# A semaphore for each finished accumulator: VectorE reads a projection's banks one by one

**Trace summary.** The page is one execution under the profiler, slowest core; times in us unless marked ns, Lnnn a source line. Parts: engine busy times, 40 slices in busy tenths (PEclk is TensorE's granted clock), DMA queues, the critical chain, the costliest instruction groups (busy, mean ns, idle before and its releaser), DMA issues. The chain is left out here.

```text
span 2611.0 us, 44240 instructions
## 1 busy us (share of the span) xinstructions
PE 2572.2 (99%) x16889; PEld 2493.1 (95%) x16889; DVE 1364.4 (52%) x2095; ACT 981.2 (38%) x1274; POOL 171.4 (7%) x338
## 2 busy tenths in 40 slices
PE   7999999999999999999999999999999999999998
PEld 5989898998999999999999999999999999999998
DVE  5455454647554555544544546755554554545545
ACT  4332323235432333333423335543333333433335
POOL 1000000002060000000000003200000000000002
PEclk9999999999999999999999999999999999999998
DMA  4637373553544444444444444344444444444443
GB/s 133 198 113 250 107 234 119 180 192 121 197 142 142 145 140 133 152 145 140 138 147 140 141 127 142 122 148 148 153 147 151 150 146 147 146 156 146 153 135 102
DMA packets 224708, 389.65 MB, mean 149 GB/s; under 512 B 25830, under 2 KB 53046, under 8 KB 223966
## 3 DMA queue, kind: packets, MB, share of 16 engines
q1 hardware_dynamic: 213925, 367.26, 44.2%
q10 hardware_dynamic: 10584, 19.67, 2.1%
HBM read 363.86 MB, written 23.43 MB: 148 GB/s over the span
## 5 line engine op out<-in xcount | busy, mean ns | idle before, releaser
L1075 DVE TENSOR_TENSOR w_lo<-w_raw,w_hi 128x1024 fp32r<-128x1024 f32 x664 | 814.6, 1232 | 988.2 <-ACT w_hi L817 985.6
L817 ACT ACTIVATE w_hi<-w_raw 128x1024 fp32r<-128x1024 f32 x664 | 699.8, 1058 | 1368.4 <-PE bank L434 1338.8
L432 PE MATMUL bank<-xh,w_hi 128*128 128x336 f32 (+2 forms) x3584 | 1133.1, 316 | 0.2 <-DVE w_lo L1075 0.2
L433 PE MATMUL bank<-xl,w_hi 128*128 128x336 f32 (+2 forms) x3584 | 1125.1, 314 | 0.0
L434 PE MATMUL bank<-xh,w_lo 128*128 128x336 f32 (+2 forms) x3584 | 1123.5, 313 | 0.0
L432 PEld LDWEIGHTS bank<-xh,w_hi 128*128 128x128 f32 x3584 | 673.1, 188 | 16.8 <-issue 15.0
L433 PEld LDWEIGHTS bank<-xl,w_hi 128*128 128x128 f32 x3584 | 674.2, 188 | 1.2 <-issue 1.0
L434 PEld LDWEIGHTS bank<-xh,w_lo 128*128 128x128 f32 x3584 | 674.9, 188 | 0.0
L432 PE MATMUL bank<-hh,w_hi 128*128 128x336 f32 (+1 forms) x1632 | 513.7, 315 | 4.5 <-issue 4.5
L433 PE MATMUL bank<-hl,w_hi 128*128 128x336 f32 (+1 forms) x1632 | 511.9, 314 | 0.0
L434 PE MATMUL bank<-hh,w_lo 128*128 128x336 f32 (+1 forms) x1632 | 511.8, 314 | 0.0
(11 more groups left out here) (266 smaller groups left out, 1046.6 us busy)
## 6 DMA issues: line engine op xcount, KB each, us to landing
w_raw<-in_w_up SPq DMA_DIRECT2D x640, 256.0 KB, 2.8
w_raw<-in_w_down SPq DMA_DIRECT2D x336, 256.0 KB, 3.4
w_raw<-in_w_mlstm_in SPq DMA_DIRECT2D x192, 256.0 KB, 3.4
area<-in_state_mlstm_C SPq DMA_DIRECT2D x32, 512.0 KB, 8.0
w_raw<-in_w_mlstm_out SPq DMA_DIRECT2D x64, 256.0 KB, 3.2
out_C_sample<-area ACTq DMA_DIRECT2D x32, 512.0 KB, 6.0
w_raw<-in_w_up SPq DMA_DIRECT2D x64, 192.0 KB, 2.5
w_raw<-in_w_pool SPq DMA_DIRECT2D x16, 256.0 KB, 3.1
```

What stands on the lines that cost most here:

```text
L432: pe.matmul(out, wh, xhk, start=first, stop=False)
L433: pe.matmul(out, wh, xlk, start=False, stop=False)
L817: nc.scalar.activation(w_hi[:, s], w_raw[:, s], ACT.Copy).then_inc(hi_done, 1)
L1075: V.tensor_tensor(w_lo[:, s], w_raw[:, s], w_hi[:, s].bitcast(F32), ALU.subtract).then_inc(lo_done, 1)
```

**Old kernel.**

| | before |
|---|---|
| median of three runs | 2614.15 us |
| profiled execution, its own time | 2613.37 us |
| its span in the profile | 2611.0 us |
| granted TensorE clock, mean | 0.995 |
| TensorE busy | 2572.2 us (99%), 16889 products |
| VectorE busy | 1364.4 us (52%) |
| ScalarE busy | 981.2 us (38%) |
| GpSimd busy | 171.4 us (7%) |

**Task.**

```python
def mlstm_mixer(u, w_in, b_gate, g_out, w_out, state, lead):
    proj = u @ w_in
    q, k, v, o, gates = jnp.split(proj, [QK_WIDTH, 2 * QK_WIDTH, 2 * QK_WIDTH + V_WIDTH, 2 * QK_WIDTH + 2 * V_WIDTH], axis=-1)
    ...
    h = h * lax.rsqrt(jnp.mean(h * h, axis=-1, keepdims=True) + EPS)
    h = h.transpose(0, 2, 1, 3).reshape(B, S, V_WIDTH) * g_out.astype(f32)
    h = h * jax.nn.sigmoid(o.astype(f32))
    return h.astype(u.dtype) @ w_out, state

def conv_ffn(u, buf, w_up, conv_w, conv_b, w_down):
    g, a = jnp.split(u @ w_up, 2, axis=-1)
    ext = jnp.concatenate([buf.astype(g.dtype), g], axis=1)
    gc = conv_b + sum(conv_w[j] * ext[:, j:j + S] for j in range(CONV_WIDTH))
    h = jax.nn.silu(gc) * a
    return h @ w_down, ext[:, -CONV_PAD:]

for layer in range(DEPTH):
    u = rms_norm(x, norm_mix[layer])
    y, ... = mlstm_mixer(u, ...) if layer % 2 == 0 else pool_mixer(u, ...)
    x = x + y
    u = rms_norm(x, norm_ffn[layer])
    y, cbuf = conv_ffn(u, st_conv[layer], w_up[layer], conv_w[layer], conv_b[layer], w_down[layer])
    x = x + y
out = rms_norm(x, norm_final)
```

**Change tried.** TensorE's last product into each accumulator but the last of a projection now raises a new semaphore, `acc_done`; the last accumulator is still told by `chunk_used`. VectorE waits before each accumulator instead of once before all. In the o projection of a head VectorE and ScalarE now take the tiles in the order 0, 1, 2, 3 instead of 2, 0, 1, 3, and the first state product waits for the third read of o instead of the first. The same `summed` goes ahead of each read in all other projections; the counts `a` are passed down.

```diff
-        evac = sem("accumulator_read")
+        evac, acc_done = sem("accumulator_read"), sem("accumulator_done")
...
@@ gemm (TensorE)
                             mm_ = split_products(banks[t][:, c0:T], kt, s, j, t * P, xhi[:, kt, c0:T], xlo[:, kt, c0:T],
                                                  kt == 0, kt == nkt - 1)
+                        if i == (nkt + 1) // 2 - 1 and t < nt - 1:
+                            mm_.then_inc(acc_done, 1)
                     mm_.then_inc(chunk_used, 1)
...
@@ head (TensorE)
-                    pe.wait_ge(evac, e + (8 + (1, 4)[k]))
+                    pe.wait_ge(evac, e + (8 + (3, 4)[k]))
...
@@ head (ScalarE)
-                for i, f in enumerate((2, 0, 1, 3)):
-                    act.wait_ge(evac, e + (9 + i))
+                for f in range(4):
+                    act.wait_ge(evac, e + (9 + f))
                     nc.scalar.activation(o[:, f], o[:, f], ACT.Sigmoid).then_inc(sig_done, 1)
...
@@ VectorE
-            def add_to_x(banks, n, c0):
+            def summed(t, nt, a, c):
+
+                if t < nt - 1:
+                    dve.wait_ge(acc_done, a + (t + 1))
+                else:
+                    dve.wait_ge(chunk_used, c)
+
+            def add_to_x(banks, n, c0, a, c):
                 for t in range(4):
+                    summed(t, 4, a, c)
                     V.tensor_tensor(x[:, 4 * n + t, c0:], banks[t][:, c0:T], x[:, 4 * n + t, c0:], ALU.add).then_inc(evac, 1)
...
@@ head (VectorE)
                 los(c, 24, 27)
-                dve.wait_ge(chunk_used, c + 24)
-                for f in (2, 0, 1, 3):
+                for f in range(4):
+                    summed(f, 4, a + 6, c + 24)
                     V.tensor_tensor(o[:, f], SA[f][:, 0:T], rbc[:, :], ALU.mult).then_inc(evac, 1)
...
-                    dve.wait_ge(sig_done, 4 * h + (2, 3, 3, 4)[f])
+                    dve.wait_ge(sig_done, 4 * h + f + 1)
...
                     los(c, 28 + 2 * n, 30 + 2 * n)
-                    dve.wait_ge(chunk_used, c + (26 + 2 * n))
-                    add_to_x((SA, SB)[n % 2], n, 0)
+                    add_to_x((SA, SB)[n % 2], n, 0, a + (9 + 3 * n), c + (26 + 2 * n))
...
@@ ffn (VectorE)
-                    dve.wait_ge(chunk_used, c + (k0 + 16))
                     step.sync()
                     for t in range(nt):
+                        summed(t, nt, a + (ab + nt - 1), c + (k0 + 16))
                         V.tensor_tensor(fh[:, t, a0:], SB[t][:, a0:T], Sp[:, t, a0:], ALU.mult).then_inc(evac, 1)
```

More of the change, by code:

```diff
@@ L68 @@
 E_END = E_FFN1 + N_PASS * E_PASS + E_TAIL
+A_HEAD = 7 * 3
+A_FFN0 = H * A_HEAD
+A_PASS = 8 * 3
+A_TAIL = 2 * (TAIL_T - 1) + 4 * 3
+A_POOL = A_FFN0 + N_PASS * A_PASS + A_TAIL
+A_FFN1 = A_POOL + 4 * 3
 G0 = [0, META - 2]
@@ L1137, in _, with head @@
             m_.then_inc(rows_ready, 1)
-            def head(h, c, e):
+            def head(h, c, e, a):
                 first = isinstance(h, int) and h == 0
@@ L1168, in head @@
                     dve.wait_ge(c_stored[0], 16 * h)
-                dve.wait_ge(chunk_used, c + 8)
                 for t in range(4):
+                    summed(t, 4, a, c + 8)
                     if t < 2:
@@ L1209, in head @@
                 los(c, 14, 19)
-                dve.wait_ge(chunk_used, c + 16)
                 for t in range(4):
+                    summed(t, 4, a + 3, c + 16)
                     V.tensor_tensor(v[:, t, 0:NP], SB[t][:, 0:NP], rbc[:, 0:NP], ALU.mult)
@@ L1284, in update, with ffn @@
                     los(c, k0 + (4, 5, 7, 8)[r], k0 + (5, 7, 8, 9)[r])
-            def ffn(i, c, e, j, nq, nt):
+            def ffn(i, c, e, j, nq, nt, a):
                 first = isinstance(j, int) and j == 0
                 a0, g0 = A0[i], G0[i]
-                eb = k0 = 0
+                ab = k0 = 0
                 V.tensor_copy(cp[:, :, 0:nq * nt], cpar[:, i, :, bass.ds(8 * j, nq * nt)])
@@ L1300, in ffn @@
                         inv_rms((2, 4)[i])
-                    dve.wait_ge(chunk_used, c + (k0 + 8))
                     if not (i == 0 and first and q == 0):
@@ L1305, in ffn @@
                     for t in range(nt):
+                        summed(t, nt, a + ab, c + (k0 + 8))
                         V.tensor_tensor(E[:, t, 2 + g0:2 + NP], SA[t][:, g0:NP], rbc[:, g0:NP], ALU.mult)
@@ L1334, in ffn @@
                     k0 += KT
-                    eb += 2 * nt
+                    ab += 2 * (nt - 1)
                 nd = (nq * nt + 1) // 2
@@ L1341, in ffn @@
                         turned(1)
-                    dve.wait_ge(chunk_used, c + (k0 + nd))
-                    add_to_x((SA, SB)[n % 2], n, a0)
+                    add_to_x((SA, SB)[n % 2], n, a0, a + (ab + 3 * n), c + (k0 + nd))
                     los(c, k0 + 4 + early, k0 + 4 + nd)
@@ L1376, in out @@
                 def out(g):
-                    dve.wait_ge(chunk_used, C_POOL + 2 * g + 2)
                     for t in range(4):
+                        summed(t, 4, A_POOL + 3 * g, C_POOL + 2 * g + 2)
                         f = 4 * g + t
@@ L1394, in _ @@
             step.base, step.n, before = 0, step.n, step.n
-            head(0, 0, 0)
+            head(0, 0, 0, 0)
             per, step.n = step.n - before, before
@@ L1398, in _ @@
                 step.base = h * per
-                head(h, h * C_HEAD, h * E_HEAD)
+                head(h, h * C_HEAD, h * E_HEAD, h * A_HEAD)
             step.base, step.n = (H - 1) * per, before
-            head(H - 1, (H - 1) * C_HEAD, (H - 1) * E_HEAD)
-            for i, c, e in ((0, C_FFN0, E_FFN0), (1, C_FFN1, E_FFN1)):
+            head(H - 1, (H - 1) * C_HEAD, (H - 1) * E_HEAD, (H - 1) * A_HEAD)
+            for i, c, e, a in ((0, C_FFN0, E_FFN0, A_FFN0), (1, C_FFN1, E_FFN1, A_FFN1)):
                 before, base = step.n, step.base
-                ffn(i, c, e, 0, 2, 4)
+                ffn(i, c, e, 0, 2, 4, a)
                 per, step.n = step.n - before, before
@@ L1407, in _ @@
                     step.base = j * per + base
-                    ffn(i, c + j * C_PASS, e + j * E_PASS, j, 2, 4)
+                    ffn(i, c + j * C_PASS, e + j * E_PASS, j, 2, 4, a + j * A_PASS)
                 step.base = (N_PASS - 1) * per + base
-                ffn(i, c + N_PASS * C_PASS, e + N_PASS * E_PASS, N_PASS, 1, TAIL_T)
+                ffn(i, c + N_PASS * C_PASS, e + N_PASS * E_PASS, N_PASS, 1, TAIL_T, a + N_PASS * A_PASS)
                 if i == 0:
```

**Estimate beforehand.** TensorE, busy 99% of the span, was taken to bound the kernel. Gains of 2.4 + 1.3 + 1.0 + 0.6 = 5.3 us gave 2608.8 us, with a range from 2606.0 to 2612.0 us.

**Effect.** About level: a run takes 0.29% less time than it did.

| | before | after |
|---|---|---|
| median, 8 runs each | 2613.82 us (2610.61 to 2614.59) | 2605.61 us (2603.33 to 2606.12) |
| ratio after / before | | 0.9971, 95% interval 0.9962 to 0.9981 |
| profiled execution, its own time | 2613.37 us | 2603.33 us |
| its span | 2611.0 us | 2601.2 us |
| TensorE busy | 2572.2 us | 2567.1 us |

The account below looks back on a forecast made before the run.

Parts of the forecast that it names:

- an early read pays only where TensorE waits: Whole kernel: earlier reads gain only where TensorE stands still for them, about 14 us of waits in all.
- the heads: End of each of four heads, first state product waiting for the first read of o: 0.6 us each, 2.4 us.
- the end: Very end, GpSimd's four additions start earlier, and TensorE waits for their sums: 1.3 us gained.
- the turn into the pooling mixer: TensorE's 2.1 us wait for a VectorE copy standing behind the same kind of reads: about 1.0 us gained.
- the last MLP passes: TensorE's 2.2 us wait for hh and hl in each MLP's last pass: 0.3 us each, 0.6 us gained.
- what stays: The 3.0 us wait at L512 stays, since a remainder needing the same projection's last chunk precedes those adds.
- the increments: Extra increments ride on products and extra waits on an idle engine, so they were counted as costing nothing.
- The strongest way to the other side: Some 370 increments each open a 0.03 us gap: 11 us less the 5.3, 2620 us; chance of slower 0.03.

**Why the prediction was right, and where a step of it was wrong.**

The prediction was 2608.8 us (2606.0 to 2612.0), faster by 5.3 us. The kernel takes 2605.61 us by its own median, 0.4 us under the range; by the ratio, 0.9971 of the 2614.15 us that the prediction started from, it is 2606.6 us, inside it. The direction and the reason were right; two terms of the sum were too small and one was too large.

**Main cause.** The time comes from the few places where TensorE, busy 99% of the span, stood still for work that hangs on VectorE's reads of accumulators, most of them complete before the read began; early reads everywhere else are worth nothing. With early reads everywhere except the o projection of the heads and the value and down projections of the last MLP passes the kernel took 2613.26 us against 2613.23 of before (ratio 1.0001, 0.9992 to 1.0010). With the o projection alone it took 2609.99 us: four steps of 0.93 us in the trace, 3.7 us, the largest part of the gain. The rest lies in the last passes of the two MLPs and the turn and the end behind them: with early reads in the value projection of these passes alone the kernel took 2612.05 us (ratio 0.9997, 0.9988 to 1.0006), with early reads in their down projections alone 2611.01 us (0.9992, 0.9983 to 1.0001). Neither is clear of noise by its median; the steps in the traces carry these two. The three gains add up to 6.6 us of the 8.2.

**Right: an early read pays only where TensorE waits.** Confirmed by the kernel with all the other early reads. VectorE's wait ahead of the residual adds fell there from 70.1 to 22.2 us, and its wait for the next chunk's high part grew by 103 us: idle time moved, not removed.

**Right in kind, too small: the heads.** The prediction took 0.6 us a head, 2.4 us, out of the 0.69 us that the profile shows as TensorE's idle time. It was 0.93 us a head, 3.7 us. The idle time is counted from the modelled end of the last product, but a product that need not wait starts 0.15 us after the one before it, inside its listed 0.32 us. From start to start the gap went from 1.01 to 0.15 us, 0.86 us; the last 0.07 is in the twelve state products themselves, from whose first start to the next product's it was 4.84 us and is 4.76 us.

**Right: the end.** Predicted 1.3 us, measured 1.50 us in the two traces, 1.33 of it between the last product and GpSimd's four sums. (The prediction counted nine products at 0.148 us and wrote 1.35 us; they are 1.33 us.) What is left, 0.17 us, is within what this stretch varies by without the early reads: 17.7 to 18.3 us in the four kernels without them, 16.2 to 17.0 us in the four with them. **Too large: the turn into the pooling mixer**, 1.0 us predicted, 0.37 measured. The VectorE copy that TensorE waits for there stands not only behind the adds but also behind a remainder whose high part comes late: ahead of that remainder VectorE was idle for 0.77 us before and 1.72 us after. VectorE's timeline before, the remainder:

```profile
1617.68 1.23 DVE L1075 TENSOR_TENSOR w_lo<-w_raw,w_hi 128x1024 fp32r<-128x1024 f32 x1 [0.77 <-ACT w_hi L817]
```

And after, the remainder and then the copy:

```profile
1611.24 1.23 DVE L1084 TENSOR_TENSOR w_lo<-w_raw,w_hi 128x1024 fp32r<-128x1024 f32 x1 [1.72 <-ACT w_hi L826]
1612.39 1.28 DVE L1369 COPY area<-bank 128x512 f32<-128x512 f32 x2
```

So most of what the adds gained was waited for again two remainders on.

**The step that failed: the last MLP passes, 0.6 us.** The waits shrank by 0.83 us, near what was predicted, since VectorE had hardly been idle before its reads. What the prediction left out is what stands behind the wait. Before, TensorE ran its next 10 to 12 products at half the clock after each of the two waits (2.31 and 2.23 us), 1.5 us each; in the profiled execution after (1.81 and 1.88 us) it did so in neither, and 3.0 us came back. The rows that show it, the granted clock of 0.50 behind the wait, are in the trace of before. In the medians the share is smaller: the 8.2 us less the 6.4 us that the waits explain (3.7 + 0.8 + 0.4 + 1.5) leave 1.8 us, about one fall fewer per run. That is an estimate: the interval of the whole gain is 5.0 to 9.9 us, and the clock behind the waits is known from one execution of each kernel only. That the profiled execution after had no fall is in part luck; it was the fastest of eight.

**What the fall depends on is settled only in part.** With the value projection's early reads taken out of the whole change the waits were 2.38 and 2.30 us and the clock fell after one of them; with those early reads alone they were 1.81 and 1.89 us and it fell after one too. Over eight traces it fell 9 times in 10 behind 2.2 to 2.4 us, once in 4 behind 1.8 to 1.9 us and not in 2 behind 1.4 to 1.5 us. So a shorter wait went with fewer falls, and that agrees with the times: with one remainder moved behind the reads, which shortened the waits to 1.4 to 1.5 us, the kernel took 2603.31 us, 2.3 us less than the whole change, of which the waits are 0.8 us. But at one and the same length of wait the fall came or did not come. The kernel before itself took 2608.8 to 2610.5 us in 8 of 47 executions, at a mean granted clock of 0.997 instead of 0.994 to 0.996 and with one and the same program. What else decides was not isolated. The Trainium skill, "TensorE: Matmul & The Clock Gate", section "What's actually happening", says that the number of slow products at a kernel's start varies from run to run of one kernel with the phase of the gate. The traces agree for the start, where the clock rose to full speed between 26.3 and 30.4 us in the eight of them; whether the falls behind the last passes depend on a phase too, no run here isolates.

**Right: what stays.** The 3.0 us of the state products of a head's sample sequences behind the adds stayed 3.0 us, because a remainder stands ahead of those adds that itself waits for the projection's last chunk. VectorE's timeline after:

```profile
188.51 1.23 DVE L1084 TENSOR_TENSOR w_lo<-w_raw,w_hi 128x1024 fp32r<-128x1024 f32 x1 [2.50 <-ACT w_hi L826]
189.65 1.74 DVE L1111 TENSOR_TENSOR x<-bank,x 128x336 f32<-128x336 f32 x4
```

The four adds are still one block of 1.74 us with no wait among them: all four accumulators were complete before the first add began.

**Right: the increments cost nothing that shows.** The strongest way to the other side was 0.03 us for each of them, 11 us. In the kernel that keeps them all and none of the places that gain, the products keep their pace over the whole span, and the ratio is 1.0001 (0.9992 to 1.0010), so at most 0.007 us each, an estimate from the upper end of the interval.

**What to carry to other kernels.**

On an engine that is busy 99% of the time, an earlier read pays only at the places in its own list of waits; everywhere else it moves idle time of the reading engine from one line to another. Before pricing such a place, look at what the reader does just ahead of the read: where it makes something that itself waits for the end of the same projection, a finer signal changes nothing, and the order of its work is the thing to change (moving one remainder behind the reads took another 0.8 us off the two waits of the last passes). Price a removed wait of TensorE from start to start, not by the idle time in brackets, and read the granted clock of the products behind it: here the slow products behind a 2.3 us wait cost another 1.5 us, in most executions and not in all. And compare medians of many executions: what one trace shows of such a fall may be chance.

**What was not expected of the hardware.**

- After waits of only 2.2 to 2.4 us TensorE's next 10 to 12 products ran at half the clock in 9 of 10 places, beginning between 0.2 us before the engine resumed and 1.5 us after it, and it took about 3 us to come back. One fall costs 1.5 us.
- The start varies with the clock: the first product of the projections stood between 45.15 and 47.49 us in the eight traces, in the same order as the moment at which the granted clock rose from half to full speed, 26.3 to 30.4 us. That alone is 2.3 us, as much as most parts of this change, so differences of spans were read from the first product on.
- A semaphore increment on the last product of each accumulator has no price that these runs can show.
